# An encoder layer with a bidirectional recurrence: the first third of a block solve on GpSimd, and one gather on SyncE, change their places

### What is the reference?

```python
def rwkv7_scan(r, decay, k, v, a_vec, b_vec, reverse):
    def step(S, inp):
        r_t, w_t, k_t, v_t, a_t, b_t = inp
        sa = jnp.einsum('bhvk,bhk->bhv', S, a_t)
        S = S * w_t[:, :, None, :] + sa[..., None] * b_t[:, :, None, :] + v_t[..., None] * k_t[:, :, None, :]
        return S, jnp.einsum('bhvk,bhk->bhv', S, r_t)
    ...
    _, ys = lax.scan(step, s0, xs, reverse=reverse)
```

### What does the change do?

The third part of the solve of pair m + 1 and the second one move one place forward (places 0 and 1 of pair m, where they were 1 and 2), and the first part of the solve of pair m + 2 is made in place 7 of pair m, which is ahead of the turns of pair m + 1. The function `walk` is used by all engines, so SyncE's send of a solution also moves, from place 2 to place 1, ahead of the even round's send. In the second part of the diff, SyncE sends for the odd round's blocks first and for the solution after them.

```diff
@@ walk
                 if m:
                     for rr, step in SCANS[i]:
                         scan(2 * m - 2 + rr, step)
-                if m + 1 < NM and i < len(STEPS):
-                    solve(m + 1, i)
+                if m + 1 < NM and i + 1 < len(STEPS):
+                    solve(m + 1, i + 1)
+                if i == len(PARTS) - 1 and m + 2 < NM:
+                    solve(m + 2, 0)
                 for rr, step in FRONTS[i]:
                     if 2 * m + AHEAD + rr < NR:
                         front(2 * m + AHEAD + rr, step)
@@ SyncE, level
                 def level(m, n, part):
                     if (n, part) == PARTS[5] and m + 1 < NM:
-                        gather_solution(sp, m + 1)
                         if 2 * m + AHEAD + 1 < NR:
                             gather_blocks(sp, 2 * m + AHEAD + 1)
+                        gather_solution(sp, m + 1)
```

### Where does the old version spend its time?

One profiled execution on the slowest core, in us unless ns is written; L12 is line 12 of the kernel. 1 busy time (PEld: TensorE's weight loads), 2 busy tenths in 40 slices (PEclk: granted clock), 3 DMA queues, 4 the chain that ended last, 5 costly groups with the idle time before them and its releaser, 6 DMA issues. The chain is left out here.

```text
span 909.7 us, 21088 instructions; the slowest of 8 cores (903.2 to 909.7 us)
## 1 busy us (share of the span) xinstructions
PE 813.6 (89%) x8742; PEld 732.5 (81%) x8742; DVE 548.4 (60%) x1085; ACT 393.9 (43%) x752; POOL 195.8 (22%) x402
## 2 busy tenths in 40 slices
PE   6899988999769996898988897989897999999995
PEld 5799987998726555687777776889896999999994
DVE  5833475667865405877854543547786866666444
ACT  5422443534524134566543333546444644444341
POOL 4411122122440241544444524000001100000001
PEclk9999997999959998999999899899998899999998
DMA  6413423342230112222121111335454466665641
GB/s 166 138 58 112 153 80 112 101 149 94 71 108 1 38 20 55 66 65 64 25 57 34 35 37 58 117 118 166 158 183 142 137 187 183 183 180 168 199 157 46
DMA packets 58394, 95.96 MB, mean 105 GB/s; under 512 B 27542, under 2 KB 34422, under 8 KB 58172
## 3 DMA queue, kind: packets, MB, share of 16 engines
q1 hardware_dynamic: 57916, 93.56, 34.2%
q0 software_dynamic: 384, 1.07, 0.5%
HBM read 81.35 MB, written 12.47 MB: 103 GB/s over the span
## 5 line engine op out<-in xcount | busy, mean ns | idle before, releaser
L87 PE MATMUL pr_u_ps<-pr_h_hi,pr_whi 128*128 128x258 f32 x456 | 135.7, 298 | 5.4 <-DVE pr_wlo L1233 3.5
L87 PE MATMUL fi_b<-en_h_hi,en_whi 128*128 128x256 f32 x448 | 129.5, 289 | 6.5 <-DVE en_h_lo L2681 5.5
L87 PE MATMUL pr_u_ps<-pr_h_hi,pr_wlo 128*128 128x258 f32 x456 | 130.6, 286 | 0.0
L87 PE MATMUL pr_u_ps<-pr_h_lo,pr_whi 128*128 128x258 f32 x456 | 130.6, 286 | 0.0
L197 DVE TENSOR_TENSOR en_wlo<-spare,en_whi 128x1024 fp32r<-128x1024 f32 (+1 forms) x100 | 119.2, 1197 | 16.9 <-ACT en_whi L192 13.7
L87 PE MATMUL fi_b<-en_h_hi,en_wlo 128*128 128x256 f32 x448 | 127.9, 285 | 0.0
L87 PE MATMUL fi_b<-en_h_lo,en_whi 128*128 128x256 f32 x448 | 127.8, 285 | 0.0
L192 ACT ACTIVATE en_whi<-spare 128x1024 fp32r<-128x1024 f32 (+1 forms) x100 | 102.8, 1031 | 23.7 <-PE fi_b L87 23.0
L87 PEld LDWEIGHTS pr_u_ps<-pr_h_hi,pr_whi 128*128 128x128 f32 x456 | 88.5, 194 | 8.1 <-DVE pr_wlo L1233 4.0
L87 PEld LDWEIGHTS fi_b<-en_h_hi,en_whi 128*128 128x128 f32 x448 | 86.9, 194 | 7.7 <-issue 6.9
L87 PEld LDWEIGHTS pr_u_ps<-pr_h_hi,pr_wlo 128*128 128x128 f32 x456 | 88.4, 194 | 0.7 <-issue 0.5
(11 more groups left out here) (349 smaller groups left out, 1887.2 us busy)
## 6 DMA issues: line engine op xcount, KB each, us to landing
spare<-w_rest SPq DMA_DIRECT2D x92, 512.0 KB, 3.7
pr_w<-w_in SPq DMA_DIRECT2D x21, 512.0 KB, 4.9
uT<-branches SPq DMA_DIRECT2D x9, 512.0 KB, 2.9
pp_work<-xT SPq DMA_DIRECT2D x16, 258.0 KB, 4.1
blocks_a<-rf_abk SPq DMA_DIRECT2D x12, 256.0 KB, 2.3
spare<-w_rest SPq DMA_DIRECT2D x8, 384.0 KB, 3.7
blocks_a<-rw_abk SPq DMA_DIRECT2D x8, 256.0 KB, 2.3
rf_abk<-uT SPq DMA_DIRECT2D x13, 128.0 KB, 2.5
```

Source lines behind the costliest of these rows:

```text
L87: mm = pe.matmul(out, w[a](k), x[b](k), start=start and k == 0 and part == 0, stop=stop and k == kt - 1 and part == 2)
```

### How long did it take before?

| | |
|---|---|
| time, median of 3 runs | 917.62 us (915.76 to 921.83) |
| profiled execution | 911.46 us, span of the slowest core 909.7 us |
| spans of the 8 cores | 903.2 to 909.7 us |
| TensorE busy | 813.6 us, 89% |
| DVE, ACT, POOL busy | 548.4, 393.9, 195.8 us |
| recurrence, from the first mask of POOL to the last | 342.4 to 568.7 us of the span |
| `blocks_a<-rf_abk`, a send of a front, issue to landing | 2.3 us, median of 12 |

### Faster or slower?

Run time went up by 5.1%.

The changed kernel takes 965.16 us (median of 4 runs, 962.86 to 965.73) where the kernel before takes 917.21 us on the same chip: 1.0514 times as long, 95% interval 1.0482 to 1.0547, 48 us slower. The forecast was 948 us, at most 961 us: right in its direction, too small in size. The profiled execution took 965.03 us, with a span of 963.2 us.

The account below looks back on a forecast made before the run. The prediction took TensorE to lead, with POOL's mask on its path or within half a microsecond of it in every pair. Its sum was 917.6 + 36 - 3.5 - 2 = 948 us, between 932 and 961 us.

Parts of the forecast that it names:

- the mask is on the path: TensorE's turn of masked blocks: POOL's mask limits it, or within half a microsecond, in every pair; mask 5.4 us later.
- two terms of the chain: Before POOL's mask: odd blocks in 2.7 us after their last issue, then five steps of the next solve, 4.1 us.
- I take 4.5 us of new wait in each of eight pairs, +36 us: TensorE's wait for POOL's mask: 4.5 us longer in each of eight pairs, +36 us in all.
- The step down from 5.4 to 4.5 us: TensorE's wait for the mask: mask 5.4 us later, 4.5 us taken; about 0.5 us of slack in some pairs.
- Other waits of TensorE absorb perhaps 2 us: TensorE's waits other than for the mask: they take up perhaps 2 us of the added wait, -2 us.
- -3.5 us: Last pair, which has no front left: later thirds end sooner, so TensorE's wait of 3.5 us goes.
- the later thirds' earlier end gives nothing back in the other pairs: Later thirds on POOL end about 4 us sooner after the mask, but the solution is gathered behind the odd send anyway.

### Why was the prediction right in direction and wrong in size?

The main cause of the measured 48 us: POOL works through its program in order, and the change put the first third of the next solve, with the wait for blocks that had only just been sent, in front of the mask that TensorE waits for. TensorE's wait for this mask rose from 12.2 us to 52.6 us. With POOL's thirds moved and SyncE's order of gathers left as it was, the kernel took 968.23 us, 1.054 of the kernel before, as much as with the whole change. Behind the longer waits TensorE's granted clock was lower, and that makes up the rest of the loss: with the waits filled by useless products the changed kernel lost some 12 to 15 us less.

Point by point:

- **That the mask is on the path, and how it is held up: right.** The prediction put the mask 5.4 us later, behind the send's landing, the gather of the blocks and 4.1 us of steps. Measured from the odd round's send to the mask, the eight pairs are 4.3 to 7.9 us later, 5.7 us in the mean. With the five steps put behind the mask the kernel took 944.83 us, 1.0262 of the kernel before. That the size came out so close is in part luck: two terms of the chain were off by about 1 us each and cancel. The blocks were in 1.5 us (mean of eight) after they had been issued and not 2.7 us, and POOL took 5.1 us (mean) from their arrival to the mask and not 4.1 us.
- **"I take 4.5 us of new wait in each of eight pairs, +36 us": this term was too small.** The eight waits grew by 43.9 us, 5.5 us each. The step down from 5.4 to 4.5 us, for slack of TensorE, had no row behind it: in five of these eight pairs TensorE had already waited before, so it had no slack there. The masks came 45.5 us later behind their sends in all and the waits grew by 43.9 us, so the slack was worth some 1.5 us in eight pairs and not 7 us. (In one of the three pairs without a wait the masked block had been ready for about 1 us when TensorE took it, and not for half a microsecond at most, as the forecast had it for every pair: mask at 444.77, turn at 446.66, where turn follows mask by 0.86 us in the pairs that waited longest.) And the term left out what else POOL does ahead of the mask. In four pairs it issues transfers (0.60, 0.60 and 1.28 us) or multiplies a tile of 128 x 1024 (2.34 us). Before, that fell into POOL's idle time, while the solution was under way; now it stands between the first third and the mask, 4.8 us in all. One of these pairs has the longest wait, 10.06 us, as these lines of POOL's timeline after show:

```profile
563.43 0.29 POOL L1924 TENSOR_TENSOR rf_Zb<-rf_Zb,rf_prod 64x50 f32<-64x50 f32 x1
563.95 2.34 POOL L2079 TENSOR_TENSOR branches<-branches,ring 128x1024 f32<-128x1024 f32 x1 [0.23 <-POOL rf_Zb L1924]
566.36 0.72 POOL L2091 TENSOR_TENSOR rw_Zd<-rf_Zc,rf_same 128x256 f32<-128x256 f32 x1
```

- **"Other waits of TensorE absorb perhaps 2 us": about right.** TensorE's idle time grew by 38.6 us (96.1 to 134.7), 1.8 us less than the wait for the mask did.
- **The clock: missing from the sum, without a reason given, and at least half of the miss.** Behind every one of the eight longer waits the granted clock stood near 0.50 for some 5 us (0.67 in one window), where in the first four pairs it had been 1.00. TensorE was busy for 14.9 us longer with the same products (11.3 us as a mean of the eight cores). Kept busy with useless products for most of its wait, the kernel took 956.02 us where the plain change took 973.12 us beside it: ratios of 1.0381 and 1.0541 to the kernel before, 15 us by the ratios and 12 us by the median span of cores 0 to 3. The Trainium skill, "TensorE: Matmul & The Clock Gate", part 1, says that the array's clock is halved after idling and comes back with sustained work; this trace agrees, with 0.50 behind waits of 4.3 to 10.1 us and, behind the wait of 6.07 us, 0.98 again from 5 to 10 us after the turn. The trace of the kernel before already showed the drop: of its six waits for the mask, those of 2.14, 2.12 and 3.55 us were followed by 0.66, 0.50 and 0.50 over 5 us (those of 0.89, 1.24 and 2.31 us by 1.00). These are the windows behind the first two, before (columns as in the section on the result):

```profile
492.00:497.00 5.00, 4.79 (x78) 4.16 (x80) 1.16 (x5) 1.37 (x3) 3.99 (x13) 0.66 0.00 0
516.00:521.00 5.00, 4.72 (x68) 4.30 (x68) 0.76 (x3) 1.37 (x3) 3.99 (x13) 0.50 0.04 8
```

- **"-3.5 us" from the last pair: right in size, its cause not shown.** The wait of 3.55 us is gone. The forecast put that down to the later thirds, which end sooner; but the wait is gone too in the kernel that has only SyncE's new order and leaves the thirds where they were.
- **That the later thirds' earlier end gives nothing back in the other pairs: right.** In none of the eight pairs did the mask of the changed kernel still wait for the solution; it waited for POOL itself.
- **SyncE's part** was counted in one chain with POOL's. Alone it costs 19 us (938.59 us, 1.0209), since the solution is gathered only after the send has landed and the blocks are issued; beside the first third it costs nothing that can be measured.

In numbers of the one pair of profiles: +40.4 us of waits for the mask, -1.8 us of other idle time and +14.9 us of slower products are the 53.5 us between the spans. The forecast had +36 - 3.5 - 2 = 30.5 us, so about 8 us are missing in the idle time and 15 us in the clock. As means of the eight cores the spans are 52.5 us apart, 11.3 us of them busy time and 41.2 us idle time, so there the two parts of the miss are equal, 11 us each. The difference of the times, 48 us, is smaller than that of the profiled spans; these are of single executions, and the profiled one of the kernel before (911.46 us) was faster than the four timed runs of the result (915.76 us and more).

What stays open: whether the first third would pay if it needed only blocks that have long been in. No kernel here tried that, since the odd round of the pair is always the last front sent.

### What carries over to other kernels?

Before work is moved into an engine's idle time, look at what that work itself waits for: if its input comes later than what the engine waited for, the idle time isn't used, it is lengthened, and everything behind it in the same program comes later. List all that the engine does between the moved work and the instruction that others wait for, and count it too. When a change adds waits to TensorE, add a second term for the products behind each wait at the lower clock: read it from a wait that the profile before already has.

### What did the runs show of the hardware?

The clock fell behind much shorter gaps than the ones that this change makes. In the traces of these kernels, gaps of TensorE of up to 1.24 us ahead of the turn (0.43, 0.56, 0.65, 0.85, 0.89, 0.99, 1.00, 1.05, 1.16, 1.24 us) were followed by a granted clock of 1.00 over the next 5 us; gaps of 1.60, 1.77 and 1.96 us by 0.66; gaps of 2.12, 2.54 and 2.99 us by 0.50. It isn't a sharp line: one of 1.49 and one of 2.31 us were followed by 1.00, those of 2.14, 2.53, 2.82 and 2.88 us by 0.66 or 0.67. And one gap that all eight traces have, 1.70 us ahead of the first turn, was followed by 1.00 in four of them and by 0.63 to 0.67 in the other four. The loss grows much less than the gaps do: as means of the eight cores, TensorE was busy for 815.0 us with 11.5 us of waits for the mask before, for 824.3 us with 27.7 us of waits with SyncE's new order alone, and for 826.3 us with 53.3 us of waits with the whole change. Behind the gap of 2.54 us 69 products passed in the next 5 us, as many as behind one of 6.07 us. So a gap of 2 to 3 us can already cost about as much in clock as one three times as long.

"DMA: Bandwidth & Descriptors" of the Trainium skill, in the anatomy of one DMA, puts most of the fixed 2 us of a transfer, there one that GpSimd issues, on the confirmation that its last byte has landed. No run here splits a send in this way. What the trace shows is that a wait of SyncE for a landed send took 2.1 to 2.7 us from the issue in all eight odd rounds of the changed kernel, 2.4 us in the mean, and the forecast had 2.3 us.
